# Identity matmuls in two waits of TensorE, and the stream rows turned in four parts

**Profiler page.** How to read it: one execution, slowest core, us unless ns; L and a number is a source line. 1 busy time by engine, 2 the same in 40 slices (tenths; PEclk the granted TensorE clock), 3 DMA queues, 4 the chain that set the end, 5 groups by cost and what they waited for, 6 DMA issues and landing times.

```text
span 909.3 us, 12514 instructions; the slowest of 8 cores (902.8 to 909.3 us)
## 1 busy us (share of the span) xinstructions
PE 861.8 (95%) x5006; PEld 624.5 (69%) x5006; DVE 609.9 (67%) x705; ACT 540.8 (59%) x716; POOL 247.2 (27%) x339
## 2 busy tenths in 40 slices
PE   3899999999999989898999999999999999999995
PEld 3799989877777657666646866666666666666653
DVE  2734233344246397583887589899988989898775
ACT  3633412542354443237868478978887778887764
POOL 1002931593569799993010000000000000000001
PEclk9899989999999999998999899999999999999998
DMA  9856443243443287998999879999999999999993
GB/s 240 141 75 71 48 49 70 61 103 82 105 94 70 59 156 137 190 195 263 315 289 344 303 259 339 347 346 328 344 344 347 332 344 344 322 344 349 347 325 109
DMA packets 62716, 202.92 MB, mean 223 GB/s; under 512 B 17149, under 2 KB 19457, under 8 KB 48738
## 3 DMA queue, kind: packets, MB, share of 16 engines
q1 hardware_dynamic: 59782, 199.20, 75.3%
q0 software_dynamic: 608, 1.78, 0.6%
q10 hardware_dynamic: 2268, 1.14, 0.5%
HBM read 200.27 MB, written 1.83 MB: 222 GB/s over the span
## 4 chain that ended last, share of the span: by engine, by line
PE 82%; DVE 8%; DMA 6%; ACT 2%; issue 1%; POOL 0%; SPq 0%; POOLq 0%; ACTq 0%; DVEq 0%
PE psum L1261 36%; PE psum L748 23%; PE psum L720 4%; PE psum L759 4%; DMA raw<-in_w_down 3%; PE psum L772 2%; DVE lo L1757 2%; DMA raw<-in_w_in 2%; DVE lo L1776 1%; PE psum L1275 1%; PE psum L842 1%; PE psum L831 1%; DMA g_rows<-in_g_post_ffn 1%; PE psum L854 1%; PE psum L900 1%
## 5 line engine op out<-in xcount | busy, mean ns | idle before, releaser
L1772 DVE SCALAR_TENSOR_TENSOR lo<-raw,g_col,hi 128x1024 fp32r<-128x1024 f32 x192 | 219.8, 1192 | 24.4 <-ACT hi L1321 21.6
L1321 ACT ACTIVATE hi<-raw,g_col 128x1024 fp32r<-128x1024 f32 x192 | 196.5, 1074 | 43.2 <-PE psum L1261 43.0
L1757 DVE SCALAR_TENSOR_TENSOR lo<-raw,g_col,hi 128x512 fp32r<-128x512 f32 (+1 forms) x96 | 112.3, 1209 | 120.9 <-ACT hi L1303 67.4
L1776 DVE TENSOR_TENSOR lo<-raw,hi 128x1024 fp32r<-128x1024 f32 x128 | 150.2, 1219 | 27.2 <-ACT hi L1324 26.9
L1324 ACT ACTIVATE hi<-raw 128x1024 fp32r<-128x1024 f32 x128 | 128.3, 1054 | 44.9 <-PE psum L1261 22.3
L748 PE MATMUL psum<-hi,xt_hi 128*128 128x512 f32 x320 | 133.5, 417 | 10.1 <-DVE lo L1757 10.1
L1261 PE MATMUL psum<-hi,ht_hi 128*80 128x512 f32 x352 | 139.3, 396 | 1.5 <-ACT sg L1711 1.5
L1261 PE MATMUL psum<-lo,ht_hi 128*80 128x512 f32 x352 | 139.0, 395 | 0.0
L1261 PE MATMUL psum<-hi,ht_lo 128*80 128x512 f32 x352 | 139.0, 395 | 0.0
L748 PE MATMUL psum<-hi,xt_lo 128*128 128x512 f32 x320 | 128.8, 403 | 0.0
L748 PE MATMUL psum<-lo,xt_hi 128*128 128x512 f32 x320 | 128.8, 402 | 0.0
(11 more groups left out here) (421 smaller groups left out, 1248.1 us busy)
## 6 DMA issues: line engine op xcount, KB each, us to landing
raw<-in_w_down SPq DMA_DIRECT2D x44, 1024.0 KB, 26.9
raw<-in_w_in SPq DMA_DIRECT2D x64, 512.0 KB, 7.0
raw<-in_w_gate SPq DMA_DIRECT2D x32, 1024.0 KB, 12.9
raw<-in_w_up SPq DMA_DIRECT2D x32, 1024.0 KB, 15.3
raw<-in_w_out SPq DMA_DIRECT2D x16, 1024.0 KB, 10.6
raw<-in_w_gate SPq DMA_DIRECT2D x16, 768.0 KB, 21.6
raw<-in_w_up SPq DMA_DIRECT2D x16, 768.0 KB, 20.4
xrow<-in_x_rows SPq DMA_DIRECT2D x4, 1024.0 KB, 12.0
```

Source lines behind the costliest of these rows:

```text
L1321: act.activation(hi_of(n)[:, half], raw_of(n)[:, half], ACT.Copy, scale=g_col[:, k:k + 1]).then_inc(hi_ready, 1)
L1757: m = dve.scalar_tensor_tensor(out=lo_of(n)[:, cols], in0=raw_of(n)[:, cols], scalar=g_col[:, k:k + 1], in1=hi_of(n)[:, cols].bitcast(F32) ...
L1772: dve.scalar_tensor_tensor(out=lo_of(n)[:, half], in0=raw_of(n)[:, half], scalar=g_col[:, k:k + 1], in1=hi_of(n)[:, half].bitcast(F32), op ...
L1776: dve.tensor_tensor(lo_of(n)[:, half], raw_of(n)[:, half], hi_of(n)[:, half].bitcast(F32), ALU.subtract).then_inc(lo_ready, 1)
```

**Timings so far.**

| what | before |
|---|---|
| median of 3 executions | 919.22 us (916.55 to 992.66) |
| profiled execution: its time | 911.38 us |
| profiled execution: span of the slowest core | 909.3 us |
| spans of the 8 cores | 902.8 to 909.3 us |
| mean granted TensorE clock of the cores | 0.975 to 0.981 |
| TensorE busy (matmuls) | 861.8 us, 95% |
| VectorE busy | 609.9 us, 67% |
| ScalarE busy | 540.8 us, 59% |
| read from HBM | 200.27 MB, 222 GB/s over the span |

**Reference program.**

```python
def layer(x, conv_buf, c0, n0, m0, sr0, si0, p):
    hm = rmsnorm(x, p['g_pre_mix'])
    mix, st = token_mixers(hm, conv_buf, c0, n0, m0, sr0, si0, p)
    x = x + rmsnorm(mix, p['g_post_mix'])
    hf = rmsnorm(x, p['g_pre_ffn'])
    ff = (jax.nn.silu(hf @ p['w_gate']) * (hf @ p['w_up'])) @ p['w_down']
    x = x + rmsnorm(ff, p['g_post_ffn'])
    return x, st
```

**Modification.** There are two fills: 12 matmuls of the identity with itself (128 x 128) once 10 of the 16 quarters of turned rows are split, and 9 once the four chunks of the mix are normalised, each ahead of the wait that stood there. The stream rows, which one call turned after tile part (0, 1) of unit 0, are turned in four calls of a quarter each, after tile parts (0, 1), (0, 2), (0, 3) and (1, 0). The banks written by the fills hold nothing that is still needed.

```diff
-            def transpose_rows(t):
-
-                pe.wait_ge(diag_ready, t + 1)
+            def keep_running(bank, count):
+
+                for _ in range(count):
+                    pe.matmul(psum[:, bank, 0:P], ident[:], ident[:], start=True, stop=True)
+
+            def transpose_rows(t, quarters=range(4)):
+
+                if quarters[0] == 0:
+                    pe.wait_ge(diag_ready, t + 1)
                 n = ROWS[t]
-                for q in range(4):
+                for q in quarters:
...
+            pe.wait_ge(tr_lo, 4 * (PT - 1) - 2)
+            keep_running(1, 12)
             pe.wait_ge(tr_lo, 4 * PT)
             for n in range(U_S5, U_V):
...
-                        if (n, i, t) == (0, 0, 1):
-                            transpose_rows(PT)
+                        if n == 0 and (i, t) in ((0, 1), (0, 2), (0, 3), (1, 0)):
+                            transpose_rows(PT, (4 * i + t - 1,) if i == 0 else (3,))
...
+            pe.wait_ge(mix_normed, 4)
+            keep_running(3, 9)
             pe.wait_ge(diag_ready, TT + 1)
             for k in range(KT):
                 m = pe.matmul(psum[:, k // 4, TO * (k % 4):TO * (k % 4 + 1)], xres[:, P * k:P * (k + 1)], hid_diag[:],
```

**Outcome.** Change in run time: -0.45%.

| what | before | after |
|---|---|---|
| median of 19 executions each | 919.79 us | 914.31 us |
| lowest | 916.55 us | 912.60 us |
| ratio, with its 95% interval | | 0.9955 [0.9942, 0.9967] |
| profiled execution: its time | 911.38 us | 912.81 us |
| profiled execution: spans of the cores | 902.8 to 909.3 us | 898.8 to 911.0 us |

The change makes the kernel 0.33% to 0.58% faster; 0.45% of 919.79 us is 4.1 us. The ratios, and the times given for a single execution, leave out executions in which a die ran at a lower clock.

A forecast was written before the change was run, and what follows sets the result against it. The prediction took supply of weights to set the late part (DMA share 0.99 at 340 GB/s from 530 to 870 us). Gains of 4.1 us and 1.7 us sum to 5.8 us, from 919.2 to 913.4 us, range 906 to 921 us.

The forecast's parts named there:

- 4.1 us from the late fill: Ahead of the feed-forward part: most of 5.1 us of idle loads, which late-freed buffers cause at 524 to 530 us, returns.
- 1.7 us from the start: Start of the kernel: half of 3.4 us counted, as VectorE or a load sometimes ends the wait in later stages.
- the half clock around the turning of the hidden rows: Behind the 2.19 us wait: 6.1 us at 0.57 and 5.1 us at 0.51 of the clock lose 2.6 us and 2.5 us.
- two clock falls: At the start: 4.7 us behind the idle wait and 4.8 us from 41.3 us, both at 0.64, lose 1.7 us each.
- the second fall: At the start, after the thin turns of the stream rows: 4.8 us from 41.3 us at 0.64, a loss of 1.7 us.
- the case for the other side: Both fills end early, 1 to 2 us idle remain, the clock falls anyway; four parts cost about 0.5 us each: 921 us.
- 1.5 us and 1.1 us: Lengths of the fills of 12 and 9 products, taken to lie inside the two waits and add nothing to the path.

**Why the prediction was nearly right, and where it missed.**

The prediction was 913.4 us, within 2%, with a range of 906 to 921 us; the median is 914.31 us. The ratio puts the gain at 3.0 to 5.3 us, and the forecast of 5.8 us (4.1 us from the late fill, 1.7 us from the start) lies somewhat above that.

**The main cause.** The kernel got faster because wide products in the wait ahead of the feed-forward part keep TensorE at full clock, and with that the first weight buffers come free early enough that the loads don't stop. With that fill alone the kernel took 915.74 us, against 920.06 us for a copy of the kernel before in the same comparison. From the first turned row to the 801st feed-forward product it takes 190.5 us instead of 194.9 us, and the DMA share of a 6 us stretch just behind the first of these products is 0.97 instead of 0.19. With thin products (16 x 16) in place of the wide ones the clock fell on all eight cores, and the whole feed-forward part took 376.3 us, against 375.7 us with no fill and 373.0 us with the wide one.

**The prediction put the half clock around the turning of the hidden rows at 2.6 us and 2.5 us: right in the main.** They were taken as the missing share of the granted clock times the stretch, 5.1 us in sum, on one core; 4.4 us came back as a mean of eight cores, and 4.6 us when a fourth product in each feed-forward unit made TensorE the limit. One core of the kernel before had lost only 3.4 us, and one core of the changed kernel still lost 1.7 us. The granted clock went between 0.5 and 1.0, 1.2 GHz and 2.4 GHz, and from 530 to 870 us, with all eight cores at work, it was 1.00 on core 7. The Trainium skill, page "TensorE: Matmul & The Clock Gate", section "What's actually happening", says that the throttled state is the default and that activity releases it. The trace agrees in so far as every half-clock stretch here ended while TensorE worked. It also shows that a busy engine alone does not hold the clock: with 34 products of 16 x 16 in the same wait, and 0.39 us of idle time left, the clock fell to 0.52 all the same.

**Supply decides how much of it is paid out: the mechanism right, the share too high.** The prediction expected 4.1 us of the 5.1 us at the end, because the loads restart earlier. With the late fill alone, against a copy of the kernel before at an equal rate of supply, 2.7 us stayed at the end of the feed-forward part. The loads had a head start of 1.11 MB, 3.3 us at 336 GB/s. That the rest is lost to supply was shown by making TensorE the limit: then the whole 4.6 us stayed, and the part behind the 801st product took 291.7 us in both kernels. The loads ran at 336 GB/s per core with a DMA share of 1.00. The Trainium skill, page "HBM Reference", section "Specifications (TRN2)", gives about 358 GB/s per core as effective; the traces stay 5% to 6% below it.

**The prediction had the start lose 3.4 us to two clock falls, and let half of that reach the end: two steps failed.** The start is the time from the first product of unit 0 to the first of unit 1. First, the second fall was told as one behind the thin turns of the stream rows, and the change parts these turns. With 12 wide products in the wait ahead of unit 0 and those turns in one piece there was no fall on any of the eight cores, and the start took 15.67 us: the second fall went with the idle wait, too. The kernel before had 18.50 us, its copy 17.92 us. So the fill alone returns 2.8 us or 2.3 us, by the execution, not 3.4 us. Second, the four parts were counted as free in the sum; only the case for the other side gave them about 0.5 us each. They cost 1.25 us together, which leaves 1.6 us or 1.0 us: 16.92 us instead of 18.50 us or 17.92 us. The 1.7 us that the prediction counted at the end came near that by chance, as half of too large a number. With the 2.7 us of the late fill, 1.0 to 1.6 us make 3.7 to 4.3 us, within the measured 3.0 to 5.3 us.

**How much of the start's gain reaches the end stays open, but the traces point to most of it.** The stretch from unit 1 to the hidden rows took 461.2 to 463.6 us as a mean of the cores in six profiled executions of the kernels with three products, and did not follow the kernel. It holds falls of the clock of its own, in the changed kernel too: the missing share of the clock times the stretch comes to 5.1 to 13.7 us by the core, and its length goes with them, 457.6 to 463.2 us on the cores that miss 8.5 us and 465.6 to 468.2 us on those that miss 13.7 us. That is more than the gain looked for. An estimate from these 48 cores, a straight line through the length of this stretch against the length of the start and the missing clock, gives a slope of -0.03 on the start with a standard error of 0.25; if the stretch took back what the start wins, it would be -1. With the changed start and a late fill that did not hold the clock, the mean span was 912.7 us against 913.0 us for the copy. With both fills and the turns in one piece, the median was 913.42 us against 915.74 us for the late fill alone, and six of its 12 executions were faster than the fastest of that kernel's ten, but the intervals of their ratios overlap.

**The fills were mis-sized.** The prediction took them to need 1.5 us and 1.1 us. A row of twelve records of 1.50 us was read as twelve products; a float32 product has two records, so it was six. The fills took 2.84 us and 2.27 us. They still ended before their wait did, so nothing was lost. Had the rows been read rightly, the prediction's case for the other side, 1 to 2 us of idle left and the clock falling all the same, would have lost its ground: 0.8 us and none were left.

**The gain can't be read from the two spans.** The profiled execution of the kernel before spans 909.3 us and that after 911.0 us, although the change gains 4 us. In the feed-forward part the cores were served 340.2 GB/s in the first and 337.1 GB/s in the second, and over 110 MB that is about 3 us. A copy of the kernel before got 335.9 GB/s, and its cores spanned 904.9 to 918.6 us.

**What to carry to other kernels.**

Look for stretches with a granted clock near 0.5 behind a wait, and fill the wait with wide products that need nothing and end before it does; thin ones, 16 x 16, did not hold the clock here. Count such stretches over all cores first: this change removed two places of half clock per core, and between them the missing share of the clock still comes to 5 to 12 us in the changed kernel. Where the loads are the limit afterwards, such a gain is paid only in bytes: ask how much earlier a buffer comes free and how much idle time of the loads that removes. Before two traces are compared in a stretch that supply decides, compare the GB/s of that stretch over all cores, and cut work into parts only if a run shows that the whole piece costs more.

**What the runs showed of the hardware that was not expected.**

- A row of thin products does not always cost the clock: 68 records of 16 x 16 in 1.86 us ahead of the hidden rows were followed by 6.6 us at 0.52. But the turns of the stream rows, 64 records with 16 rows in 2.04 us, amid wide products left the clock at 1.00. The runs do not tell what makes the difference: the shape (16 x 16 weights in the first, 16 x 64 in the second), the 2 us of products with 16 rows just ahead of the first, or the narrower ones, 80 x 80, that follow it.
- The same wait does not always bring the clock down. In the four executions with no fill at the start, 32 cores in all, every core waited 3.4 to 3.5 us: 22 had both falls, 4 only the first (1.4 to 1.6 us behind the first product), 3 only one behind the thin turns (5.2 us behind it), and 3 none. In the four executions with the fill none of 32 cores fell.
- A fill does not hold the clock on every core. Ahead of the feed-forward part all 32 cores of the four executions without wide products fell; with them 29 of 32 did not, and 3 ran 3.4 us at half clock around the end of the turning, which made their early feed-forward stretch 191.8 us instead of 190.2 to 190.6 us.
- The first wide product behind a thin one takes 0.46 us to the next start instead of 0.23 us, at full clock.
- The rate at which all eight cores are served in the feed-forward part was 335.5 to 340.2 GB/s as the mean of the cores in six profiled executions, 335.9 and 340.2 GB/s for one and the same kernel, while within an execution the cores lie within 0.7% of each other. Whether that is the chip or the execution is not shown.
